# Cross attention with the values stationary, the probabilities divided by GpSimd, in one block with the mixer's output stage

**Profiler page.** The page is one execution under the profiler, slowest core; times in us unless marked ns, Lnnn a source line. Parts: engine busy times, 40 slices in busy tenths (PEclk is TensorE's granted clock), DMA queues, the critical chain, the costliest instruction groups (busy, mean ns, idle before and its releaser), DMA issues. The chain is left out here.

```text
span 2733.2 us, 28240 instructions
## 1 busy us (share of the span) xinstructions
PE 2476.5 (91%) x9824; PEld 1302.9 (48%) x9824; DVE 857.1 (31%) x1507; ACT 410.3 (15%) x1003; POOL 286.5 (10%) x303
## 2 busy tenths in 40 slices
PE   6999999898995999999994999989996899999992
PEld 4667676644642444444442464634553344444440
DVE  3344352642243111111115273665136111111114
ACT  2122121211310000000001051411221000000001
POOL 0000000320000000000004030351000000000003
PEclk9999999999997999999996999999998899999996
DMA  6010101105136999999994110110023899999996
GB/s 208 24 31 15 46 16 61 38 1 231 53 146 231 389 403 403 403 403 403 403 381 158 32 24 24 69 39 0 31 72 143 310 401 404 403 404 403 403 393 237
DMA packets 204297, 563.07 MB, mean 206 GB/s; under 512 B 33104, under 2 KB 70864, under 8 KB 204112
## 3 DMA queue, kind: packets, MB, share of 16 engines
q1 hardware_dynamic: 182208, 493.64, 47.4%
q0 software_dynamic: 12000, 42.74, 4.5%
q10 hardware_dynamic: 10032, 25.96, 2.4%
HBM read 506.19 MB, written 55.05 MB: 205 GB/s over the span
## 5 line engine op out<-in xcount | busy, mean ns | idle before, releaser
L1965 PE MATMUL pair<-W,yT 128*128 128x512 f32 x1056 | 465.4, 599 | 0.0
L1965 PEld LDWEIGHTS pair<-W,yT 128*128 128x128 f32 x1056 | 199.2, 191 | 241.2 <-issue 238.8
L1978 PE MATMUL pO<-hT,yT 128*64 128x512 f32 x1056 | 233.9, 595 | 13.0 <-ACT yT L2071 12.0
L2007 PE MATMUL pair<-W,yT 128*128 128x512 f32 x528 | 232.3, 593 | 0.0
L808 PE MATMUL pU<-hT,W 128*128 128x256 f32 x768 | 174.7, 380 | 5.2 <-DVE W L950 2.4
L2112 DVE TENSOR_TENSOR tmp<-probT,pair 128x512 f32<-128x512 f32 x33 | 22.7, 688 | 460.1 <-ACT probT L2050 460.1
L808 PEld LDWEIGHTS pU<-hT,W 128*128 128x128 f32 x768 | 142.2, 190 | 26.2 <-issue 5.0
L2007 PEld LDWEIGHTS pair<-W,yT 128*128 128x128 f32 x528 | 97.7, 190 | 112.1 <-issue 112.1
L1978 PEld LDWEIGHTS pO<-hT,yT 128*64 128x64 f32 x1056 | 75.4, 137 | 150.3 <-issue 150.3
L1133 PE MATMUL pair<-hT,W 128*128 128x512 f32 x320 | 139.8, 599 | 3.3 <-SPq L85 3.3
L2116 DVE TENSOR_TENSOR tmp<-probT,pO 64x512 f32<-64x512 f32 x33 | 22.4, 679 | 359.0 <-ACT probT L2054 359.0
(11 more groups left out here) (313 smaller groups left out, 2946.6 us busy)
## 6 DMA issues: line engine op xcount, KB each, us to landing
W<-in_moe_w_gate_up_dram SPq DMA_DIRECT2D x132, 1024.0 KB, 12.7
hT<-in_moe_w_gate_up_dram SPq DMA_DIRECT2D x132, 1024.0 KB, 16.1
W<-in_moe_w_down_dram SPq DMA_DIRECT2D x66, 1024.0 KB, 16.2
yT<-in_moe_w_down_dram SPq DMA_DIRECT2D x66, 1024.0 KB, 13.4
y_rows<-prob ACTq DMA_DIRECT2D x33, 512.0 KB, 6.7
y_rows<-qk SPq DMA_DIRECT2D x31, 512.0 KB, 14.7
W<-in_hyb_w_in_dram SPq DMA_DIRECT2D x24, 512.0 KB, 3.8
y_rows<-yT ACTq DMA_DIRECT2D x66, 128.0 KB, 6.3
```

What stands on the lines that cost most here:

```text
L1965: ins = nc.tensor.matmul(A[:, 512 * h:512 * h + 512], xt_l[:, k, :], gu_l[:, k, 512 * h:512 * h + 512], start=(k == 0), stop=(k == KD - 1))
L1978: ins = nc.tensor.matmul(pO[HS * (1 - h):HS * (1 - h) + HS, :], xt_s[:, k, :], gu_s[:, k, 512 * h:512 * h + 512], start=(k == 0), stop=(k ...
L2007: ins = nc.tensor.matmul(B[:, 512 * h:512 * h + 512], ht_l[:, f, :], dn_l[:, f, 512 * h:512 * h + 512], start=(f == 0), stop=(f == 3))
```

**Starting point.**

| | us |
|---|---|
| time, median of 3 runs (lowest to highest) | 2734.83 (2733.21 to 2737.17) |
| the profiled execution's own time | 2735.03 |
| its span in the trace | 2733.2 |
| TensorE matmul busy (PE) | 2476.5 (91%) |
| TensorE weight load busy (PEld, overlaps PE) | 1302.9 (48%) |
| VectorE busy (DVE) | 857.1 (31%) |
| ScalarE busy (ACT) | 410.3 (15%) |
| GpSimd busy (POOL) | 286.5 (10%) |

**Computes.**

```python
def cross_attention(h, mem_k, mem_v, w_q, w_o):
    B, S, _ = h.shape
    q = (h @ w_q).reshape(B, S, XATTN_HEADS, XATTN_HEAD_DIM)
    s = jnp.einsum('bshd,bmhd->bhsm', q, mem_k).astype(jnp.float32) * (XATTN_HEAD_DIM ** -0.5)
    p = jax.nn.softmax(s, axis=-1)
    o = jnp.einsum('bhsm,bmhd->bshd', p.astype(mem_v.dtype), mem_v).reshape(B, S, XATTN_W)
    return o @ w_o
...
    for l in range(DEPTH):
        h = rmsnorm(x, norm_mix[l])
...
        x = x + cross_attention(rmsnorm(x, norm_xattn[l]), mem_k, mem_v, xattn_w_q[l], xattn_w_o[l])
        x = x + hier_moe(rmsnorm(x, norm_ffn[l]), moe_w_group[l], moe_b_group[l], moe_w_router[l],
                         moe_b_router[l], moe_w_gate_up[l], moe_w_down[l])
    return rmsnorm(x, final_norm)
```

**Change tried.** The programs of `cross_attention` are no longer a block of their own. The function returns five functions, one for each engine, and `strassen_stream` calls them at the end of its own programs, without a barrier. TensorE multiplies the first half of the first projection ahead of the mixer's last but one transposes, and the second half ahead of the last ones; scores 0 come ahead of projection 1. GpSimd multiplies the probabilities in place by the reciprocal sums ahead of their transposes. The values are the stationary operand, and the product has the layout of `yT`, so that ScalarE copies `pO` straight to `yT`; the output transposes and VectorE's scaling are gone. VectorE takes the reciprocal of the next step ahead of its copy of this step's transposes.

```diff
-        def strassen_stream(name, gain, w_ready, bias=None, preload=None):
+        def strassen_stream(name, gain, w_ready, rest, bias=None, preload=None):
...
+                    rest_sync(sp, (multiplied, NPR * NT))
...
+                    rest_gpsimd(pool, (multiplied, NPR * NT))
...
+                    rest_scalar(act)
...
+                    rest_vector(dve)
...
-                    transposes(NB - 2)
-                    transposes(NB - 1)
+
+                    pe.wait_ge(ev_done, 8)
+                    pe.wait_ge(added, read_at[(NPR * NT - 5) // NPR, ORDER[(NPR * NT - 5) % NPR]])
+                    rest_tensor(pe, [lambda: transposes(NB - 2), lambda: transposes(NB - 1)],
+                                [(added, v)], (ev_done, 2 * NB))
...
-            osb = [tmp[:, 0:512], tmp[:, 512:1024]]
+            pT_by_block = probT[:, :].rearrange("p (r b n) -> p b r n", r=4, b=MB)
...
+            def on_gpsimd(pool, products):
+                if l == 0:
+                    pool.wait_ge(*products)
+                    nc.gpsimd.memset(zero_rows, 0.0).then_inc(zeroed, 1)
+                for s in range(NS):
+                    pool.wait_ge(inverted, s + 1)
+                    nc.gpsimd.tensor_tensor(PR[s % 2], PR[s % 2],
+                                            rsum[:, s % 2, :].unsqueeze(2).broadcast_to([P, 4, MEM]),
+                                            ALU.mult).then_inc(divided, 1)
...
+                def turn(s):
+                    pe.wait_ge(divided, s + 1)
...
+                def weigh(s):
+                    pe.wait_ge(copied0, s + 1)
+                    pe.wait_ge(copied1, s + 1)
+                    wait(pe, o_stored, s)
+                    for b in range(MB):
+                        ins = nc.tensor.matmul(pO[:, :], memV[:, b, P * (s // 2):P * (s // 2) + P],
+                                               pT_by_block[:, b], start=(b == 0), stop=(b == MB - 1))
+                    ins.then_inc(weighed, 1)
+
+                pe.wait_ge(cross_w_loaded[l], 64)
+                for h in range(2):
+                    for k in range(4 * h, 4 * h + 4):
+                        ins = nc.tensor.matmul(pU[:, :], slot[0][:, k, :], hT[:, k, 0:512],
+                                               start=(k == 0), stop=(k == KD - 1))
+                    if h:
                         ins.then_inc(chunk, 1)
...
+                    last_transposes[h]()
+                for need in all_added:
+                    pe.wait_ge(*need)
+                scores(0)
+                pe.wait_ge(*all_evacuated)
+                project_chunk(1)
+                project_chunk(2)
+                scores(1)
+                for s in range(NS):
+                    turn(s)
+                    if s + 2 < NS:
+                        scores(s + 2)
+                    weigh(s)
+                    if s + 3 < NS:
+                        project_chunk(s + 3)
...
+                def store(s):
+                    act.wait_ge(weighed, s + 1)
+                    nc.scalar.activation(yT[:, s // 2, 512 * (s % 2):512 * (s % 2) + 512], pO[:, :],
+                                         ACT.Copy).then_inc(o_stored, 1)
...
+                def reciprocals(s):
+                    dve.wait_ge(exped, s + 1)
+                    wait(dve, divided, s - 1)
+                    nc.vector.reciprocal(rsum[:, s % 2, :], psum_[:, s % 2, :]).then_inc(inverted, 1)
+
+                reciprocals(0)
+                for s in range(NS):
+                    if s + 1 < NS:
+                        reciprocals(s + 1)
+                    dve.wait_ge(turned1, s + 1)
+                    wait(dve, weighed, s)
+                    nc.vector.tensor_copy(probT[:, 512:1024], C[:, 512:1024]).then_inc(copied1, 1)
+                    if s + 2 < NS:
+                        maxima(s + 2)
+
+            return on_sync, on_gpsimd, on_tensor, on_scalar, on_vector
...
-        strassen_stream("mix0", 2, (s_wo[0], 32), preload=lambda sp: load_cross(sp, 0))
+        strassen_stream("mix0", 2, (s_wo[0], 32), cross_attention(0), preload=lambda sp: load_cross(sp, 0))
...
-            cross_attention(l)
-            end_phase()
```

More of the change, by code:

```diff
@@ L507, in strassen_stream @@
                     read_at[t, which] = v
+            rest_sync, rest_gpsimd, rest_tensor, rest_scalar, rest_vector = rest
             with nc.Block() as block:
@@ L1343, in cross_attention @@
             weighed = sem(name + "_pv")
-            scaled = sem(name + "_o_scaled")
-            o_turned = sem(name + "_oT_psum")
+            divided = sem(name + "_prob_divided")
             o_stored = sem(name + "_oT_stored")
@@ L1356, in wait @@
                     eng.wait_ge(s, n)
[L1358 to L1381, removed]
-                        ins.then_inc(chunk, 1)
[L1384 to L1476, removed]
-                            keep_queries(s + 3)
-                    store(NS - 1)
-                @block.vector
-                def _(dve):
-                    def maxima(s):
-                        dve.wait_ge(scored, s + 1)
-                        wait(dve, exped, s - 1)
-                        nc.vector.tensor_reduce(nmax[:, s % 2, :], SC[s % 2], AX, ALU.max,
-                                                negate=True).then_inc(maxed, 1)
-                    maxima(0)
-                    maxima(1)
-                    for s in range(NS):
-                        dve.wait_ge(exped, s + 1)
-                        nc.vector.reciprocal(rsum[:, s % 2, :], psum_[:, s % 2, :]).then_inc(inverted, 1)
-                        dve.wait_ge(turned1, s + 1)
-                        wait(dve, weighed, s)
-                        nc.vector.tensor_copy(probT[:, 512:1024], C[:, 512:1024]).then_inc(copied1, 1)
-                        if s + 2 < NS:
-                            maxima(s + 2)
-                        dve.wait_ge(weighed, s + 1)
-                        dve.wait_ge(inverted, s + 1)
-                        wait(dve, o_turned, s - 1)
-                        nc.vector.tensor_tensor(osb[s % 2].rearrange("p (r e) -> p r e", r=4),
-                                                pO[:, :].rearrange("p (r e) -> p r e", r=4),
-                                                rsum[:, s % 2, :].unsqueeze(2).broadcast_to([P, 4, P]),
-                                                ALU.mult).then_inc(scaled, 1)
@@ new lines, in on_sync @@
+            def on_sync(sp, products):
+                sp.wait_ge(*products)
+                load_out_matrix(xattn_w_o[l], 1 + 2 * l)(sp)
+                if l == 0:
+                    sp.wait_ge(zeroed, 1)
+                    for r0, r1 in unwritten:
+                        sp.dma_start(y_dram[r0:r1, :], zero_rows[0:r1 - r0, :]).then_inc(cleared, 16)
+            def on_gpsimd(pool, products):
+                if l == 0:
+                    pool.wait_ge(*products)
[5 more added lines that the diff above has]
+                                            ALU.mult).then_inc(divided, 1)
@@ new lines, in on_tensor, with project_chunk, scores @@
+            def on_tensor(pe, last_transposes, all_added, all_evacuated):
+                def project_chunk(s):
+                    wait(pe, q_ready, s)
+                    for k in range(KD):
+                        ins = nc.tensor.matmul(pU[:, :], slot[s // 2][:, k, :],
+                                               hT[:, k, 512 * (s % 2):512 * (s % 2) + 512],
+                                               start=(k == 0), stop=(k == KD - 1))
+                    ins.then_inc(chunk, 1)
+                def scores(s):
+                    pe.wait_ge(q_ready, s + 1)
+                    wait(pe, exped, s - 1)
+                    for r in range(4):
+                        ins = nc.tensor.matmul(SC[s % 2][:, r, :], Q[s % 4][:, r * P:(r + 1) * P],
+                                               memK[:, s // 2, :], start=True, stop=True)
+                    ins.then_inc(scored, 1)
+                def turn(s):
+                    pe.wait_ge(divided, s + 1)
+                    for r in range(4):
+                        if r % 2 == 0:
+                            wait(pe, (copied0, copied1)[r // 2], s)
+                        for b in range(MB):
+                            ins = nc.tensor.transpose(C[:, (2 * r + b) * P:(2 * r + b + 1) * P],
+                                                      PR[s % 2][:, r, b * P:(b + 1) * P], ident[:])
+                        if r % 2:
+                            ins.then_inc((turned0, turned1)[r // 2], 1)
+                def weigh(s):
+                    pe.wait_ge(copied0, s + 1)
+                    pe.wait_ge(copied1, s + 1)
+                    wait(pe, o_stored, s)
+                    for b in range(MB):
+                        ins = nc.tensor.matmul(pO[:, :], memV[:, b, P * (s // 2):P * (s // 2) + P],
[5 more added lines that the diff above has]
+                        ins = nc.tensor.matmul(pU[:, :], slot[0][:, k, :], hT[:, k, 0:512],
```

(58 more changed lines are left out.)

**Outcome.** Run time went down by 0.58%.

| | before, us | after, us |
|---|---|---|
| time, median of 4 runs each (lowest to highest) | 2736.0 (2733.21 to 2738.32) | 2720.05 (2719.08 to 2720.97) |
| the profiled execution's span | 2733.2 | 2719.2 |

The ratio is 0.9942, with a 95% interval of 0.9925 to 0.9959: 16 us, or 0.6%, faster. The prediction was 2709 us with a range of 2702 to 2717, so the direction was right and the gain was about three fifths of the forecast 26 us.

A forecast was written before the change was run, and what follows sets the result against it. TensorE's queue was taken to set the cross attention's pace. Start 10.7 us (9.7 plus 1.7 less about 0.7), middle steps 2 and tail 0.5 made about 13 us a layer, 26 for two: 2709 us, range 2702 to 2717.

The forecast's parts named there:

- the forecast 26 us: Whole kernel: about 13 us gained a layer, 26 for two layers of equal build.
- the start: Start of the cross attention, first layer: projection 1 begins near 643.6 instead of 653.30 us, a gain of 9.7 us.
- the middle steps: Four steps of the cross attention gain 2 us, from output transposes occupying about 0.44 us of a step.
- the last ones: Three last steps, no projection to hide behind: removed transpose and scaling offset by division and output bank; 0.5 us gain taken.
- the forecast wait for the single output bank: Tail of the stage: the single output bank waits for its store, offsetting savings; no separate size given.
- the division that was charged there too: Tail's last three steps: a division of 1.89 us on 128x1024 pays back the missing output transpose and scaling.
- The rival, that each division holds its step: Middle steps: buffers of two make steps wait; sixteen waits of 1.89 us, 30 us, time 2739 us; slower 0.03.
- the start of the first step: Around projection 1, first layer: scores 0 (1.7 us) already done, about 0.7 us given back.
- 1.7 us for scores already done: Start of the stage: scores 0 are done by the time projection 1 begins, 1.7 us gained beside the 9.7.
- about 0.7: Start of the stage: about 0.7 us goes back because VectorE takes one more reciprocal ahead of the copy.
- later stages should simply start earlier: Stages after the cross attention: expected just to start earlier, with no further gain or loss given.

**Why the prediction was right in direction and 11 us too low.**

**The main cause.** The measured gain of 16 us comes from joining the two blocks: the cross attention runs at the end of the mixer's block, without a barrier, with its first projection between the mixer's last transposes. With the old attention in this joined block the kernel took 2717.53 us beside 2735.22 before; with the new attention alone, in its own block behind the barrier, it took 2739.75. The gain fell short of the forecast 26 us because VectorE's program has the first reciprocal behind the second maxima, so that the first division is late and TensorE waits for it: with that one line moved the changed kernel took 2712.74 us, 7.3 us less.

The stage of the first layer, cut at TensorE's starts in the traces (us; a is the start of the last mixer product to projection 1, b on to projection 3, c on to projection 7, d on to the first matmul of the next stage):

| kernel | a | b | c | d | sum |
|---|---|---|---|---|---|
| before | 21.77 | 23.11 | 47.09 | 21.72 | 113.69 |
| the change | 12.20 | 26.01 | 45.06 | 21.20 | 104.47 |
| the change, first reciprocal moved | 12.20 | 22.53 | 45.07 | 21.19 | 100.99 |
| new attention alone | 21.08 | 26.89 | 45.06 | 21.11 | 114.14 |
| joined block alone | 12.20 | 22.24 | 47.10 | 21.80 | 103.34 |

The parts add up: a follows the joined block alone, c and d the attention alone, and b both (23.11 less 0.87 of the joined block, plus 3.78 of the attention, is 26.02). The second layer went from 113.14 to 104.48 us in the change, 101.00 with the line moved.

- **Right: the start.** The prediction let the first projection fill the waits for the normalised rows, and projection 1 start 9.7 us sooner. Measured: 9.57 us (a), and 9.02 in the second layer. In the first layer four waits of TensorE, 6.91 us together, left this stretch: 2.26 and 2.42 us in front of the last two transposes, 1.54 at the barrier, and 0.69 for ScalarE's copy of the first queries. The first projection took 9.93 us before and two times 3.60 after. The other way went 1.80 us, since scores 0 now stand ahead of projection 1. No run takes the barrier away and leaves the waits unfilled, so what the barrier costs by itself is not shown. Before, the two waits in front of the transposes and the one at the barrier had left TensorE at a granted clock of 0.50, its lower level of 1.2 GHz, from 642 to 648 us; after, the stretch has 1.00. The first of the waits in the trace before, then the windows of the kernel before and after; the columns are the stretch, its length, then busy time and instructions of PE, PEld, DVE, ACT and POOL, the granted clock, the DMA share and GB/s:

```profile
635.67 1.09 PE L651 MATMUL pair<-ident,prob 128*128 128x128 f32 x8 [2.26 <-DVE prob L578]
```

```profile
642.00:648.00 6.00, 5.31 (x7) 2.25 (x8) 0.00 (x0) 0.00 (x0) 0.95 (x1) 0.50 0.69 228
```

```profile
631.00:641.00 10.00, 10.00 (x35) 5.12 (x35) 4.33 (x8) 1.85 (x5) 2.00 (x3) 1.00 0.60 236
```

- **Right: the middle steps; the last ones partly by luck.** 2 us were forecast for the four steps between projections 3 and 7, mostly from the output transposes (0.44 us a step), and 2.03 were measured (c). For the last steps 0.5 was forecast and 0.52 measured (d), but 0.5 was a figure taken, not added up: the forecast wait for the single output bank is there (1.76 us), while the division that was charged there too makes no wait of TensorE; VectorE's copy of the probabilities does (0.83 us). The rival, that each division holds its step, did not happen: between two divisions GpSimd idles over 9 us in the middle steps, and TensorE waits for a division once a layer.
- **Wrong: the start of the first step.** For the stretch from projection 1 to projection 3 the prediction took off 1.7 us for scores already done and gave back "about 0.7" for one more reciprocal ahead of VectorE's copy, so b should have become about 22.1 us. It became 26.01. The wait of the first transposes for the first division was put at nothing, and that is the step that failed. The reciprocal of step 0, on which that division depends, stands behind the maxima of step 1 in VectorE's program, and those wait for scores 1; so the division, which starts at 652.92 when the line is moved, started at 661.04, and TensorE waited 3.37 us. Before, the order did no harm, since the reciprocal was needed only after the values. The wait also let the clock fall: the scores behind it took 3.53 us, and the clock granted from 664.0 to 667.3 us was 0.50. With the line moved b is 22.53 us, within half a microsecond of the forecast, and the same stretch keeps the clock at 1.00. That the forecast of b comes so close then is in part luck: with the old attention in the joined block, where no reciprocal was added, b is 22.24, since 0.69 us of the 1.7 go into the wait for ScalarE's copy of the queries, which now stands in front of projection 2 with no scores to cover it; the one more reciprocal lengthens the wait in front of the values from 1.17 to 1.56 us, 0.39 and not 0.7. The windows of the change, and of the change with the line moved:

```profile
657.00:662.00 5.00, 2.62 (x11) 1.58 (x9) 1.31 (x2) 1.68 (x6) 0.96 (x1) 1.00 1.02 405
662.00:667.00 5.00, 4.01 (x16) 3.39 (x17) 0.87 (x2) 1.44 (x5) 2.83 (x2) 0.70 1.02 407
```

```profile
662.00:667.00 5.00, 3.44 (x10) 1.47 (x9) 2.02 (x4) 3.37 (x14) 1.90 (x1) 1.00 1.02 407
```

The Trainium skill, "Perfetto Trace Analysis", section "Tensor Engine Instruction (MATMUL, LD_WEIGHTS)", says that VectorE, ScalarE and GpSimd are strict first-in first-out; the trace agrees, with a 0.17 us reciprocal at 660.79 whose input was ready at 652.5. The Trainium skill, "TensorE: Matmul & The Clock Gate", Part 1, says that the array runs at 1.2 GHz after idling and at 2.4 GHz when busy; the trace agrees, with 0.50 and 1.00 of full speed in the stretches above.

- **Partly wrong: "later stages should simply start earlier".** In the two layers this stage gained 17.9 us together (9.22 and 8.66), the span 14.0 and the medians 16. About the same is missing in the three other kernels (24.8 gained in the stages and 22.5 in the medians with the line moved; 20.2 and 17.7 with the joined block alone; 1.6 lost and 4.5 lost with the attention alone). In the trace of the change they lie in places the diff doesn't touch: 1.3 us in the wait for the first gather of the first experts (11.28 after, 10.02 before), and about 2 us in the last gathers, where GpSimd's issue took 1.99 us in four steps against 1.63. The first of these goes with the new attention in these traces: it is 11.44 with the line moved and 11.30 with the attention alone, but 10.15 with the old attention in the joined block; why is not shown. The second is near 1.63 in all three of those kernels, so nothing shows it to be a cost of the change. What takes the rest is not settled; with one trace of each kernel, scatter can't be told from a cost.

So of the 11 us missed, the order of VectorE's program explains about 7, as moving the line shows (7.3 in the medians, 3.48 a layer in the traces of the first layer). Of the other 4, about 1 lies in the stage itself, which gains 24.8 us with the line moved where 26 were forecast, and 2 to 3 are this rest.

**What to carry to other kernels.**

When a change puts a small operation onto the path of another engine, look up what stands in front of it in its own engine's program, and what that waits for: an instruction that was harmless while its result was needed late can cost its whole wait once it is needed early. Joining two stages so that independent matmuls fill the waits at their border gained 9.57 and 9.02 us at the two borders here, part of it because TensorE's clock no longer fell. Time the parts of a change alone: the new arithmetic lost 4.5 us by itself here, and was worth about 5 us (from 2717.53 with the old attention in the joined block to 2712.74 with the new one) once one line was in its place.

**What the runs showed of the hardware.**

Four matmul instructions of 128x512 took 1.72 us of TensorE in the step (678.60 to 680.32) and sixteen of 128x128 took 1.78 (686.40 to 688.18 before): both stream 2,048 columns, and which operand is stationary made 0.06 us of difference. GpSimd's multiplication of 128x1024 took 1.89 us in this stage, the same as elsewhere in the kernel (1893 ns). One with VectorE's copy and maxima and ScalarE's copy running beside it (at 663.24 us in the kernel with the line moved) took 1.90 us:

```profile
L1381 POOL TENSOR_TENSOR prob<-prob,rsum 128x1024 f32<-128x1024 f32 x16 | 30.3, 1892 | 150.1 <-DVE rsum L1495 150.1
```

One wait of 3.37 us cost TensorE about 1.6 us more, in the eight instructions behind it (3.53 us against 1.89 to 1.97), at a granted clock of 0.50 from 664.0 to 667.3 us.
